# Weights and states of an eight-core hybrid decoder layer, laid out block by block on the host

## The chip, the cores and the metric

The kernel runs on the 8 cores of one Trainium2 chip, four cores on each of two dies. Every core handles one prompt and sixteen short sample sequences, and loads all the weights for itself. The metric is the device time of one execution in microseconds, taken on the slowest core. What the host does to the arrays before and after the launch is not in that time.

## The reference, cut to what matters

One decoder layer of width 1024 is evaluated for 8 prompts of 2048 tokens and for 128 sample sequences of 8 tokens that continue a stored recurrent state:

```
mod = silu(c) @ w_ada + b_ada                     # six sections of 1024: sh1 sc1 g1 sh2 sc2 g2
h = rmsnorm(x) * (1 + sc1) + sh1
z = h @ w_in                                      # 3072 columns: q f i g u v, 512 each
oa, s_new = hgrn2_mixer(zq, zf, zi, zg, ..., s0)  # recurrence with a state of 4 x 128 x 128 per sequence
ob, v_rows = chunk_mlp_mixer(zu, zv, ...)         # w_spatial, 128 positions a chunk
x = x + g1 * rmsnorm(concat(oa, ob) @ w_out)
h2 = rmsnorm(x) * (1 + sc2) + sh2
x = x + g2 * rmsnorm((silu(h2 @ w_gate) * (h2 @ w_up)) @ w_down)
```

The outputs are x, the states s_new of prompts and samples, and the rows v of the last chunk.

## The kernel before, in words

The program is written for each engine by hand, and semaphores tie the engines together (the class `Events`; `at` posts, `by` and `all` name what is waited for). The tokens of a core are 17 tiles of 128: prompt tiles 1 to 16 in groups of four, and tile 0, the 16 sample sequences of 8 tokens.

TensorE's order is one list (`pe_order`). First come the transposes of group 1's normed tokens, and between them the two `ada` sections that give the first modulation. Then come the projections of group 1 with `w_in` (`f`, `q`, then `zi`, `zv`, `zu`, `zg`), and rounds R = 8 to 24, each of which carries one tile through the recurrence, the spatial mixer and `project_out`. The sixteen quarters of the other four `ada` sections are multiplied two ahead of round 8 and two in each of rounds 8 to 14. Rounds 20 to 24 hold the sample tile; in rounds 21 to 24 the 16 stored states are updated, four a round (`seq`). These rounds already carry the first 16 gate and up units; the others follow, then the down projection of tiles 1 to 8, and the gate, up and down work of the other nine tiles.

Weights are float32 in HBM and bfloat16 in SBUF, and the cast is done by the transfer. All of them are issued by POOL (GpSimd) on its queue, called software_dynamic in the profile, between POOL's other instructions:

- `load_ada` (L1385): four chunks of 512 columns at the program's start, then `load_quarter` (L1388): sixteen blocks of 256 columns.
- `load_pair` (L1534) brings F and Q of `w_in` in four halves of 256 columns, then comes `norm_rstd("0")` on POOL, on which the first transposes wait, and then `load_cols` (L1537) brings I, V, U and G, 512 columns each.
- `w_out` in one transfer (L1559).
- `blocks_upto` (L1518): 88 blocks of `w_gate` and `w_up`, 128 columns each, into a ring of eight places; a block is loaded again for the second half of the tiles. `load_down` (L1605): 22 blocks of 128 rows.

SP (SyncE) issues everything without a cast on its own queue, hardware_dynamic, in the order of its program: token tiles `xa` and `xr` (4 KB a row), the stores `x1d` and `yp`, the transposing transfers `ktok`, `oabT` and `hT`, and the states. `load_s0` (L1669) and `store_s0` (L1677) move a state of 128 x 512 floats in four places; the load of sequence j + 3 waits in SP's program until the store of sequence j - 1 has landed. ScalarE waits for each loaded state (`hSb`, L855), TensorE for that copy, VectorE updates the state in its place (L1231, L1235), and the store waits for that.

In HBM each weight is the reference's matrix, with a row of 6144, 3072, 1024 or 2816 floats, so the transfer of a block takes one short piece of a row for each of 8 row groups and each partition. The states are four separate 128 x 128 matrices.

Of the kernel before, what the change touches and what calls it, by code (L numbers as in the profile page):

```python
# [41 lines left out]
NRING = 8  # L42
# [134 lines left out]
def build_nc():  # L177
    nc = bass.Bass("TRN2", target_bir_lowering=False, dynamic_dma_scratch_size=8192)
    din = lambda n, s: nc.dram_tensor(n, s, F32, kind="ExternalInput").ap()
    dout = lambda n, s: nc.dram_tensor(n, s, F32, kind="ExternalOutput").ap()  # L180
    xp = din("xp", [SEQ, D]); xs = din("xs", [128, D]); s0 = din("s0", [NSAMP, 4, 128, 128])
    call = din("call", [17, D]); vecs = din("vecs", [128, 128]); wspat = din("wspat", [4, 128, 128])
    w_ada = din("w_ada", [D, 6 * D]); w_in = din("w_in", [D, 3072]); w_out = din("w_out", [D, D])
    w_gate = din("w_gate", [D, DFF]); w_up = din("w_up", [D, DFF]); w_down = din("w_down", [DFF, D])
    yp = dout("yp", [SEQ, D]); ys = dout("ys", [128, D]); o_sp = dout("o_sp", [4, 128, 128])
    o_ss = dout("o_ss", [NSAMP, 4, 128, 128]); o_vp = dout("o_vp", [128, 512]); o_vs = dout("o_vs", [128, 512])
# [3 lines left out]
    wada_v = w_ada.rearrange("(kc p) n -> p kc n", p=128)  # L190
    win_v = w_in.rearrange("(kc p) n -> p kc n", p=128)
    wout_v = w_out.rearrange("(kc p) n -> p kc n", p=128)
    wg_v = w_gate.rearrange("(kc p) n -> p kc n", p=128)
    wu_v = w_up.rearrange("(kc p) n -> p kc n", p=128)
# [5 lines left out]
    with ExitStack() as es:  # L200
# [21 lines left out]
        Sst = T("Sst", [128, 512], F32); Sbf = T("Sbf", [128, 512], BF16)  # L222
# [11 lines left out]
        scT = T("scT", [128, 8, 17], BF16)  # L234
# [20 lines left out]
        s0slot = [Gbc[:, 1, 0:512], Gbc[:, 1, 512:1024], gv[:], tg[:]]  # L255
# [5 lines left out]
        hS = hS_f.rearrange("p (k n) -> p k n", k=8)  # L261
# [4 lines left out]
        wsraw = mt[:, 0:512]; wtmp = mt[:, 512:1024]  # L266
# [5 lines left out]
        ada_at = {2: wO[:, 0:4096], 3: wO[:, 4096:8192], 0: qk[1][:, 0:4096], 1: hT1_f}  # L272
        adq_at = [qk[1][:, 0:2048], qk[1][:, 2048:4096]] + [(xS_b, Gbc1_b, hSb[:])[n % 3] for n in range(14)]
# [18 lines left out]
        buf_of = lambda g: (g - 1) % 2  # L292
# [26 lines left out]
        l_ada = [Ev("ld_ada%d" % sec, range(2), 16) for sec in range(2)]  # L319
# [3 lines left out]
        l_wo = Ev("ld_wo", [0], 16)  # L323
# [70 lines left out]
        wide = False  # L394
# [50 lines left out]
        def pe_program(e):  # L445
# [17 lines left out]
            def project(out, lhs, rhs):  # L463
                for kc in range(8):
                    i_ = e.matmul(out, lhsT=lhs(kc), rhs=rhs(kc), start=(kc == 0), stop=(kc == 7))  # L465
                return i_

            def ada(sec):
                b = take("ada", sec)
                e.wait_ge(*l_ada[sec].all())  # L470
                for half in range(2):
                    ch = sec * 2 + half
                    w = ada_at[ch].rearrange("p (k n) -> p k n", k=8)
                    for jj in range(4):
                        col = (half * 4 + jj) * 17
                        i_ = project(b[:, col:col + 17], lambda kc: w[:, kc, jj * 128:(jj + 1) * 128], lambda kc: scT[:, kc, :])
# [11 lines left out]
            def by_head(kind, g, h, out):  # L488
                if g == 0:
                    for hh in range(4):  # L490
                        i_ = project(out[:, hh * 128:(hh + 1) * 128], lambda kc: wI[:, kind, kc, hh * 128:(hh + 1) * 128], lambda kc: hS[:, kc, :])
# [880 lines left out]
        def pool_program(e):  # L1372
# [10 lines left out]
            e.tensor_copy(out=Rep8[:].rearrange("p (j i) -> p j i", i=8), in_=bc(ident[0:8, 0:8], [[0, 16], [1, 8]])).then_inc(*e_con.at("Rep8"))  # L1383

            def load_ada(ch):  # L1385
                e.dma_start(out=ada_at[ch].rearrange("p (k n) -> p k n", k=8), in_=wada_v[:, :, ch * 512:(ch + 1) * 512]).then_inc(*l_ada[ch // 2].at(ch % 2))

            def load_quarter(n):  # L1388
                sec, k = QUARTERS[n]
                c0 = sec * D + k * 256  # L1390
# [159 lines left out]
            for i in (1, 2, 3, 4):  # L1550
                if i == 2:
                    norm_rstd("1")
                value_rstd(i)
                value_gain(i)
                if i < 3:
                    load_quarter(2 * i - 2)
                    load_quarter(2 * i - 1)
                elif i == 3:
                    e.dma_start(out=wO[:].rearrange("p (k n) -> p k n", k=8), in_=wout_v).then_inc(*l_wo.at(0))  # L1559
                else:  # L1560
                    load_quarter(4)
                if i == 3:
                    keys(1)
# [78 lines left out]
        def sp_program(e):  # L1642
# [26 lines left out]
            def load_s0(j):  # L1669
                if j == 2:  # L1670
                    e.wait_ge(*e_vl.by(0))
                    e.wait_ge(*e_vr.by(0))
                elif j == 3:
                    e.wait_ge(*e_sg.by(0))
                e.dma_start(out=s0slot[j % 4].rearrange("p (h v) -> p h v", h=4), in_=s0[j].rearrange("h k v -> k h v")).then_inc(*l_s0[j % 4].at(j // 4))

            def store_s0(j):  # L1677
                e.wait_ge(*e_sn2.by(j))
                e.dma_start(out=o_ss[j].rearrange("h k v -> k h v"), in_=s0slot[j % 4].rearrange("p (h v) -> p h v", h=4)).then_inc(*s_ss[j % 4].at(j // 4))
                if j >= 1 and j + 3 < NSAMP:  # L1680
                    e.wait_ge(*s_ss[(j - 1) % 4].by((j - 1) // 4))
                    load_s0(j + 3)
# [27 lines left out]
            e.dma_start(out=wsraw.rearrange("p (h s) -> p h s", h=4), in_=wspat.rearrange("h t s -> t h s")).then_inc(*l_ws.at(0))  # L1710
# [153 lines left out]
```

## Time and profile before

| What | us |
|---|---|
| Median of 3 runs | 947.29 |
| The 3 runs | 950.42, 947.29, 941.27 |
| Span of the profiled execution, slowest core (core 0) | 944.7 |
| Spans of the 8 cores in it | 929.7 to 944.7 |
| PE busy in the span | 842.6 (89%) |
| DVE, ACT, POOL busy | 418.6, 297.4, 401.9 |

The span runs from the first to the last instruction of a core. The page tells no time of the profiled execution beside it; the median of the runs is 2.6 us above the span. PE is TensorE, PEld its weight loads, DVE is VectorE, ACT is ScalarE. The DMA share is the time of all transfer packets over the time of 16 DMA engines, and it can pass 1 where the packets of an engine overlap. A row of the windows gives, after the stretch and its length, the busy time of PE, PEld, DVE, ACT and POOL with the number of instructions, then TensorE's mean granted clock (1 is full speed), the DMA share and GB/s. The bytes of a casting transfer are the bfloat16 bytes that it writes; it reads twice as many.

### The profile page before, as it was taken

How to read it: one execution, taken by the hardware profiler on the slowest of the kernel's cores; microseconds unless marked ns; L12 is line 12 of the kernel's file. 1: busy time of each engine (PE TensorE's matmuls, PEld its weight loads, DVE VectorE, ACT ScalarE, POOL GpSimd, SP SyncE). 2: the span in 40 equal slices, each digit the busy share in tenths (PEclk: the TensorE clock that was granted, in tenths of full speed). 3: DMA queues.
4: the chain of work that ended last, by engine and by line, in shares of the span. 5: the costliest groups of instructions: out<-in, count | busy, mean ns of one | idle time of the engine just before them, and what ended most of it. 6: DMA issues, size and time to landing. Idle time of an engine off the chain costs nothing.

```text
span 944.7 us, 15187 instructions; the slowest of 8 cores (929.7 to 944.7 us)
## 1 busy us (share of the span) xinstructions
PE 842.6 (89%) x4750; PEld 421.9 (45%) x4836; DVE 418.6 (44%) x630; ACT 297.4 (31%) x614; POOL 401.9 (43%) x456
## 2 busy tenths in 40 slices
PE   0479879999899896778889999999999999999995
PEld 0334434554454464334344444444455555554442
DVE  1176356876989976777441422133322222211111
ACT  3145543446457455323222311112111111110110
POOL 4213545766768779535233552143422222202233
PEclk9988877888999999899999999999999999999998
DMA  9999994699544349979999499946587777701332
GB/s 177 153 152 200 131 207 62 124 172 170 117 106 169 85 79 194 201 185 208 195 191 154 66 146 157 140 122 182 182 110 68 67 68 68 67 1 45 113 111 89
DMA packets 198031, 123.69 MB, mean 131 GB/s; under 512 B 134449, under 2 KB 180657, under 8 KB 197954
## 3 DMA queue, kind: packets, MB, share of 16 engines
q0 software_dynamic: 124848, 49.82, 48.1%
q1 hardware_dynamic: 73106, 72.89, 29.0%
q8 instruction: 42, 0.69, 0.3%
q14 instruction: 35, 0.29, 0.1%
HBM read 139.86 MB, written 22.81 MB: 172 GB/s over the span
## 4 chain that ended last, share of the span: by engine, by line
PE 69%; DMA 12%; DVE 7%; issue 6%; POOL 2%; SPq 2%; ACT 2%; POOLq 0%; DVEq 0%; ACTq 0%
PE pp L465 45%; PE pp L633 17%; DMA wI<-w_in 4%; PE pp L496 3%; DMA o_ss<-gv 2%; DMA xa<-xp 2%; DVE xa L1034 1%; DMA oabT<-oab 1%; PE pp L655 1%; DMA o_ss<-Gbc 1%; PE pp L589 1%; DMA gv<-s 1%; DVE Pi L1104 1%; DVE Sst L1150 1%; DVE Pb L1082 1%
## 5 line engine op out<-in xcount | busy, mean ns | idle before, releaser
L465 PE MATMUL pp<-hT,qk 128*128 128x512 bf16 x855 | 200.1, 386 | 7.0 <-DVE wI L1244 3.3
L465 PE MATMUL pp<-wI,hT 128*128 128x512 bf16 x506 | 131.9, 420 | 6.7 <-DMA wI<-w_in 4.6
L465 PEld LDWEIGHTS pp<-hT,qk 128*128 128x128 bf16 x880 | 85.7, 99 | 106.6 <-issue 13.2
L728 ACT ACTIVATE junk<-pp 128x128 bf16<-128x128 f32 (+1 forms) x102 | 53.5, 524 | 203.9 <-PE pp L633 132.5
L1508 POOL TENSOR_TENSOR xr<-mt,xr 128x1024 f32<-128x1024 f32 x34 | 82.6, 2430 | 40.4 <-DVE mt L1212 33.9
L1212 DVE SCALAR_TENSOR_TENSOR mt<-pp,rm,Gbc 128x1024 f32<-128x1024 f32 x34 | 42.5, 1251 | 124.2 <-POOL rm L1405 124.1
L465 PEld LDWEIGHTS pp<-wI,hT 128*128 128x128 bf16 x512 | 53.9, 106 | 79.8 <-issue 54.4
L1244 DVE TENSOR_TENSOR wI<-Pi,pp 128x512 bf16<-128x512 f32 x45 | 30.9, 687 | 127.0 <-ACT Pi L884 127.0
L1244 DVE TENSOR_TENSOR wI<-Pb,pp 128x512 bf16<-128x512 f32 x43 | 29.6, 688 | 122.0 <-ACT Pb L884 122.0
L1530 POOL DMA_DIRECT2D qk<-w_gate x33 | 30.2, 914 | 123.4 <-PE pp L465 123.4
L465 PE MATMUL pp<-wO,oabT 128*128 128x512 bf16 x266 | 68.0, 413 | 8.7 <-DMA oabT<-oab 8.0
L884 ACT ACTIVATE Pi<-pp 128x512 f32<-128x512 f32 (+1 forms) x55 | 29.6, 538 | 128.0 <-PE pp L465 128.0
L1403 POOL TENSOR_SCALAR rm<-ssm 128x1 f32<-128x1 f32 x34 | 8.1, 237 | 141.8 <-ACT junk L728 141.0
L633 PE MATMUL pp<-vx,wI 128*128 128x512 bf16 x282 | 67.1, 379 | 0.3
L496 PE MATMUL pp<-hT,wI 128*128 128x512 bf16 x237 | 64.1, 422 | 2.2 <-issue 0.4
L884 ACT ACTIVATE Pb<-pp 128x512 f32<-128x512 f32 (+1 forms) x55 | 29.0, 526 | 116.6 <-PE pp L465 116.6
L633 PE MATMUL pp<-wO,wI 128*128 128x512 bf16 x251 | 59.9, 379 | 0.3
L1104 DVE RECIPROCAL Pi<-Pb 128x512 f32<-128x512 f32 x17 | 56.9, 3345 | 0.0
L655 PE MATMUL pp<-ident,xa 128*128 128x128 f32 x160 | 26.0, 321 | 26.5 <-DVE xa L1034 20.2
L465 PEld LDWEIGHTS pp<-wO,oabT 128*128 128x128 bf16 x272 | 27.9, 105 | 43.1 <-issue 24.8
L633 PEld LDWEIGHTS pp<-vx,wI 128*128 128x128 bf16 x288 | 28.2, 98 | 34.0
L465 PE MATMUL pp<-hT,vst 128*128 128x512 bf16 x172 | 41.4, 379 | 0.2
(256 smaller groups left out, 1282.3 us busy)
## 6 DMA issues: line engine op xcount, KB each, us to landing
x1d<-xr SPq DMA_DIRECT2D x17, 512.0 KB, 4.2
xr<-x1d SPq DMA_DIRECT2D x17, 512.0 KB, 3.4
qk<-w_gate POOLq DMA_DIRECT2D x33, 256.0 KB, 7.1
xa<-xp SPq DMA_DIRECT2D x16, 512.0 KB, 10.7
xr<-xp SPq DMA_DIRECT2D x16, 512.0 KB, 6.8
xa<-x1d SPq DMA_DIRECT2D x16, 512.0 KB, 5.5
yp<-xr SPq DMA_DIRECT2D x16, 512.0 KB, 2.6
qk<-w_up POOLq DMA_DIRECT2D x22, 256.0 KB, 8.4
```

Source lines behind the costliest of these rows:

```text
L465: i_ = e.matmul(out, lhsT=lhs(kc), rhs=rhs(kc), start=(kc == 0), stop=(kc == 7))
L496: i_ = e.matmul(out, lhsT=wI[:, kind, kc, h * 128:(h + 1) * 128], rhs=hT[:, buf_of(g), kc, :], start=(kc == 0), stop=(kc == 7))
L589: i_ = e.matmul(pp[3][:, half * 512:(half + 1) * 512], lhsT=(selP if n % 2 == 0 else selS)[:], rhs=grow[n][0:17, half * 512:(half + 1) * 5 ...
L633: i_ = e.matmul(pr[:, half * 512:(half + 1) * 512], lhsT=act_at(j, part, c0, 128), rhs=wd_at[j][:, half * 512:(half + 1) * 512], start=(j ...
L655: i_ = e.transpose(out=out[:, t * 128:(t + 1) * 128], in_=xa[:, t, c * 128:(c + 1) * 128], identity=ident[:])
L728: e.activation(out=junk[:, 0:n], in_=src, func=AF.Square, scale=scale, accum_out=acc).then_inc(*out_ev[0].at(out_ev[1]))
L884: e.activation(out=tf[n % 2][:, 0:w], in_=bank(fills["gu", u][0][0])[:, 0:w], func=AF.Silu).then_inc(*e_si.at(u))
L1104: e.reciprocal(out=Pi[:], in_=Pb[:]).then_inc(*e_Pi.at((g, h)))
L1212: e.scalar_tensor_tensor(out=mt[:], in0=pr[:, :], scalar=rm[:, 0:1], in1=Gbc[:, smp, :], op0=ALU.mult, op1=ALU.mult).then_inc(*e_mt.at((ki ...
L1244: e.tensor_tensor(out=act_at(u[1], u[2], 0, n), in0=tf[k % 2][:, 0:n], in1=bank(fills["gu", u][0][1])[:, 0:n], op=ALU.mult).then_inc(*e_ac ...
L1508: e.tensor_tensor(out=xr[:, b, :], in0=mt[:], in1=xr[:, b, :], op=ALU.add).then_inc(*(e_x1 if kind == "m" else e_y).at(i))
L1530: e.dma_start(out=ring[k % NRING].rearrange("p (k n) -> p k n", k=8), in_=(wg_v if w == "gate" else wu_v)[:, :, j * 128:(j + 1) * 128]).th ...
```

## The change

The host hands the weights over in blocks: `w_ada` as 24 blocks of 256 columns, `w_in` as six kinds, `w_out` as one, `w_gate` and `w_up` as 22 each. Within a block all that one partition gets lies in one contiguous run. The states and `w_spatial` are handed over with the 4 heads of a partition side by side, and the output states come back like that and are put in order on the host. The transfers follow, and name pieces of 512 floats (2 KB) inside each run. In SBUF the F and Q kinds of `w_in` now lie in two halves of 256 columns, and an `ada` chunk in two blocks of 256; the matmuls that read them take their 128 columns at other addresses. No engine's instructions change their order.

```diff
-    w_ada = din("w_ada", [D, 6 * D]); w_in = din("w_in", [D, 3072]); w_out = din("w_out", [D, D])
-    w_gate = din("w_gate", [D, DFF]); w_up = din("w_up", [D, DFF]); w_down = din("w_down", [DFF, D])
+    w_ada = din("w_ada", [24, 128, 2048]); w_in = din("w_in", [6, 128, 4096]); w_out = din("w_out", [128, 8 * D])
+    w_gate = din("w_gate", [NJ, 128, D]); w_up = din("w_up", [NJ, 128, D]); w_down = din("w_down", [DFF, D])
...
+        wI_k = lambda kind: wI_f[:, kind * 4096:(kind + 1) * 4096]
+        head_w = lambda kind, h, kc: wI_k(kind)[:, (h // 2) * 2048 + kc * 256 + (h % 2) * 128:(h // 2) * 2048 + kc * 256 + (h % 2) * 128 + 128]
...
-                    i_ = e.matmul(out, lhsT=wI[:, kind, kc, h * 128:(h + 1) * 128], rhs=hT[:, buf_of(g), kc, :], start=(kc == 0), stop=(kc == 7))
+                    i_ = e.matmul(out, lhsT=head_w(kind, h, kc), rhs=hT[:, buf_of(g), kc, :], start=(kc == 0), stop=(kc == 7))
...
-                e.dma_start(out=ada_at[ch].rearrange("p (k n) -> p k n", k=8), in_=wada_v[:, :, ch * 512:(ch + 1) * 512]).then_inc(*l_ada[ch // 2].at(ch % 2))
+                e.dma_start(out=ada_at[ch].rearrange("p (q k n) -> p q k n", q=2, k=4), in_=w_ada[2 * ch:2 * ch + 2].rearrange("q p (k n) -> p q k n", k=4)).then_inc(*l_ada[ch // 2].at(ch % 2))
...
-                e.dma_start(out=adq_at[n].rearrange("p (k n) -> p k n", k=8), in_=wada_v[:, :, c0:c0 + 256]).then_inc(*l_adq[n % 5].at((sec, k)))
+                e.dma_start(out=adq_at[n].rearrange("p (k n) -> p k n", k=4), in_=w_ada[sec * 4 + k].rearrange("p (k n) -> p k n", k=4)).then_inc(*l_adq[n % 5].at((sec, k)))
...
-                    e.dma_start(out=ring[k % NRING].rearrange("p (k n) -> p k n", k=8), in_=(wg_v if w == "gate" else wu_v)[:, :, j * 128:(j + 1) * 128]).then_inc(*l_blk[k % NRING].at((sg_, j, w)))
+                    e.dma_start(out=ring[k % NRING].rearrange("p (k n) -> p k n", k=2), in_=(w_gate if w == "gate" else w_up)[j].rearrange("p (k n) -> p k n", k=2)).then_inc(*l_blk[k % NRING].at((sg_, j, w)))
...
-                e.dma_start(out=wI[:, k], in_=win_v[:, :, WCOL[k]:WCOL[k] + 512]).then_inc(*l_win[k].at(0))
+                e.dma_start(out=wI_k(k).rearrange("p (k n) -> p k n", k=8), in_=w_in[k].rearrange("p (k n) -> p k n", k=8)).then_inc(*l_win[k].at(0))
...
-                    e.dma_start(out=wO[:].rearrange("p (k n) -> p k n", k=8), in_=wout_v).then_inc(*l_wo.at(0))
+                    e.dma_start(out=wO[:].rearrange("p (k n) -> p k n", k=16), in_=w_out.rearrange("p (k n) -> p k n", k=16)).then_inc(*l_wo.at(0))
...
-                e.dma_start(out=s0slot[j % 4].rearrange("p (h v) -> p h v", h=4), in_=s0[j].rearrange("h k v -> k h v")).then_inc(*l_s0[j % 4].at(j // 4))
+                e.dma_start(out=s0slot[j % 4], in_=s0[j]).then_inc(*l_s0[j % 4].at(j // 4))
...
-                e.dma_start(out=o_ss[j].rearrange("h k v -> k h v"), in_=s0slot[j % 4].rearrange("p (h v) -> p h v", h=4)).then_inc(*s_ss[j % 4].at(j // 4))
+                e.dma_start(out=o_ss[j], in_=s0slot[j % 4]).then_inc(*s_ss[j % 4].at(j // 4))
```

The built programs show the shapes that the transfers carry: partitions, then pieces, then floats of a piece. POOL's first weight transfers before:

```order
L1386 DMA wO<-w_ada 128x8x512 x2
L1386 DMA qk<-w_ada 128x8x512
L1386 DMA hT<-w_ada 128x8x512
L1395 MEMSET onesb 128x1
L1396 MEMSET nhalf 128x4
L1397 MEMSET PK 128x128
L1398 MEMSET Sst 128x512
L1399 MEMSET vst 128x512
L1535 DMA wI<-w_in 128x8x256 x4
L1403 TENSOR_SCALAR rp<-ssp 128x4
L1405 TENSOR_TENSOR rp<-rp,nhalf 128x4
L1538 DMA wI<-w_in 128x8x512 x4
```

The same place of the changed program:

```order
L1382 DMA wO<-w_ada 128x2x2048 x2
L1382 DMA qk<-w_ada 128x2x2048
L1382 DMA hT<-w_ada 128x2x2048
L1390 MEMSET onesb 128x1
L1391 MEMSET nhalf 128x4
L1392 MEMSET PK 128x128
L1393 MEMSET Sst 128x512
L1394 MEMSET vst 128x512
L1530 DMA wI<-w_in 128x2048 x4
L1398 TENSOR_SCALAR rp<-ssp 128x4
L1400 TENSOR_TENSOR rp<-rp,nhalf 128x4
L1533 DMA wI<-w_in 128x4096 x4
```

The first gate and up blocks on POOL, in round 20, before:

```order
L1508 TENSOR_TENSOR xr<-mt,xr 128x1024
L1530 DMA qk<-w_gate 128x8x128
L1530 DMA qk<-w_up 128x8x128
L1530 DMA qk<-w_gate 128x8x128
L1530 DMA qk<-w_up 128x8x128
```

The same place of the changed program:

```order
L1503 TENSOR_TENSOR xr<-mt,xr 128x1024
L1525 DMA qk<-w_gate 128x1024
L1525 DMA qk<-w_up 128x1024
L1525 DMA qk<-w_gate 128x1024
L1525 DMA qk<-w_up 128x1024
```

The order is the same, and the shapes differ: neighbouring pieces of a run are joined when the program is built, so the 2 KB pieces that the source names do not stand in it. A quarter of `w_ada` is 128 x 2048, `w_out` 128 x 8192, and a state 128 x 512 where it was 128 x 4 x 128.

## Rows read from the trace of the kernel before

**Rows 1.** Windows of the span: us, PE, PEld, DVE, ACT, POOL, clock, DMA, GB/s.

```profile
0.00:68.00 68.00, 27.85 (x235) 18.32 (x238) 21.78 (x30) 20.04 (x33) 20.03 (x36) 0.99 1.08 161
68.00:110.00 42.00, 41.03 (x189) 19.80 (x191) 22.51 (x35) 19.99 (x35) 19.04 (x25) 0.79 1.10 169
110.00:140.00 30.00, 20.27 (x137) 9.84 (x137) 16.58 (x32) 14.15 (x31) 11.57 (x13) 0.74 1.07 204
...
236.00:360.00 124.00, 116.87 (x759) 63.59 (x770) 109.31 (x163) 69.22 (x155) 91.70 (x97) 0.97 0.46 119
360.00:420.00 60.00, 41.03 (x271) 22.15 (x275) 42.17 (x64) 23.20 (x60) 30.77 (x35) 0.86 1.04 180
420.00:477.00 57.00, 49.14 (x291) 23.53 (x295) 31.92 (x55) 16.08 (x34) 27.48 (x30) 0.97 1.32 218
477.00:600.00 123.00, 119.39 (x551) 55.31 (x561) 33.39 (x50) 30.34 (x53) 47.16 (x61) 0.99 1.07 131
```

**Rows 2.** The chain of work that ended last: start us, us, what.

```profile
11.75 15.56 issue
...
29.68 37.96 DMA wI<-w_in
...
111.92 22.73 DMA xa<-xp
...
367.77 10.85 DMA oabT<-oab
...
430.73 11.63 DMA o_ss<-gv
...
443.85 9.64 DMA o_ss<-Gbc
...
455.53 11.47 DMA o_ss<-gv
467.06 7.95 DMA gv<-s
```

**Rows 3.** Timeline, 0 to 70 us: start us, us, engine, operation.

```profile
3.30 2.04 POOL L1386 DMA_DIRECT2D wO<-w_ada  x2
...
8.84 2.91 POOL L1535 DMA_DIRECT2D wI<-w_in  x3 [0.54 <-POOL vst L1399]
...
27.33 0.89 POOL L1535 DMA_DIRECT2D wI<-w_in  x1 [15.58 <-issue]
...
41.89 1.01 PE L465 MATMUL pp<-scT,qk 128*128 128x17 bf16 x32 [4.16 <-DMA hT<-w_ada]
```

**Rows 4.** DMA queues, 18 to 30 us: packets, MB, share of 16 engines.

```profile
q0 software_dynamic: 1992, 2.01, 116.4%
```

**Rows 5.** DMA queues, 39 to 48 us: packets, MB, share of 16 engines.

```profile
q0 software_dynamic: 2780, 1.43, 128.9%
```

**Rows 6.** DMA queues, 545 to 590 us: packets, MB, share of 16 engines.

```profile
q0 software_dynamic: 18073, 6.84, 135.5%
```

**Rows 7.** DMA queues, 356 to 358 us.

```profile
q1 hardware_dynamic: 208, 0.79, 103.9%
```

**Rows 8.** DMA queues, 374 to 381 us.

```profile
q0 software_dynamic: 2319, 0.58, 98.1%
q1 hardware_dynamic: 1889, 0.46, 62.6%
```

**Rows 9.** DMA queues of the page, whole span.

```profile
q0 software_dynamic: 124848, 49.82, 48.1%
q1 hardware_dynamic: 73106, 72.89, 29.0%
```

**Rows 10.** DMA issues: count, KB each, median us to landing.

```profile
o_ss<-Gbc SPq DMA_DIRECT2D x8, 256.0 KB, 8.2
...
oabT<-oab SPq DMA_TRANSPOSE x17, 4.8
...
o_vp<-Pi SPq DMA_DIRECT2D x1, 256.0 KB, 4.0
```

More of the change, by code:

```diff
@@ L180, in build_nc @@
     dout = lambda n, s: nc.dram_tensor(n, s, F32, kind="ExternalOutput").ap()
[L181 to L186 removed]
+    xp = din("xp", [SEQ, D]); xs = din("xs", [128, D]); s0 = din("s0", [NSAMP, 128, 512])
+    call = din("call", [17, D]); vecs = din("vecs", [128, 128]); wspat = din("wspat", [128, 512])
+    w_ada = din("w_ada", [24, 128, 2048]); w_in = din("w_in", [6, 128, 4096]); w_out = din("w_out", [128, 8 * D])
+    w_gate = din("w_gate", [NJ, 128, D]); w_up = din("w_up", [NJ, 128, D]); w_down = din("w_down", [DFF, D])
+    yp = dout("yp", [SEQ, D]); ys = dout("ys", [128, D]); o_sp = dout("o_sp", [128, 512])
+    o_ss = dout("o_ss", [NSAMP, 128, 512]); o_vp = dout("o_vp", [128, 512]); o_vs = dout("o_vs", [128, 512])
     x1d = nc.dram_tensor("x1d", [17, 128, D], F32).ap()
@@ L189, in build_nc @@
     yp_t = yp.rearrange("(n p) d -> n p d", p=128)
[L190 to L194, printed above, removed]
     x_of = lambda i: xs if i == 0 else xp_t[i - 1]
@@ L472, in ada @@
                     ch = sec * 2 + half
[L473 removed]
+                    w = ada_at[ch].rearrange("p (q k n) -> p q k n", q=2, k=8)
                     for jj in range(4):
                         col = (half * 4 + jj) * 17
[L476 removed]
+                        i_ = project(b[:, col:col + 17], lambda kc: w[:, jj // 2, kc, jj % 2 * 128:(jj % 2 + 1) * 128], lambda kc: scT[:, kc, :])
                 i_.then_inc(*e_ada.at(sec))
@@ L490, in by_head @@
                     for hh in range(4):
-                        i_ = project(out[:, hh * 128:(hh + 1) * 128], lambda kc: wI[:, kind, kc, hh * 128:(hh + 1) * 128], lambda kc: hS[:, kc, :])
+                        i_ = project(out[:, hh * 128:(hh + 1) * 128], lambda kc: head_w(kind, hh, kc), lambda kc: hS[:, kc, :])
                     return i_
@@ L1534, in load_pair @@
             def load_pair(kind, p):
-                e.dma_start(out=wI[:, kind, :, p * 256:(p + 1) * 256], in_=win_v[:, :, WCOL[kind] + p * 256:WCOL[kind] + (p + 1) * 256]).then_inc(*l_win[kind, p].at(0))
+                e.dma_start(out=wI_k(kind)[:, p * 2048:(p + 1) * 2048].rearrange("p (k n) -> p k n", k=4), in_=w_in[kind, :, p * 2048:(p + 1) * 2048].rearrange("p (k n) -> p k n", k=4)).then_inc(*l_win[kind, p].at(0))
             def load_cols(k):
-                e.dma_start(out=wI[:, k], in_=win_v[:, :, WCOL[k]:WCOL[k] + 512]).then_inc(*l_win[k].at(0))
+                e.dma_start(out=wI_k(k).rearrange("p (k n) -> p k n", k=8), in_=w_in[k].rearrange("p (k n) -> p k n", k=8)).then_inc(*l_win[k].at(0))
             load_pair(F_, 0)
@@ L1709, in sp_program @@
             e.wait_ge(*e_ada.by(0))
-            e.dma_start(out=wsraw.rearrange("p (h s) -> p h s", h=4), in_=wspat.rearrange("h t s -> t h s")).then_inc(*l_ws.at(0))
+            e.dma_start(out=wsraw, in_=wspat).then_inc(*l_ws.at(0))
             for k, (dst, row) in enumerate(((lng, R_LNG), (lnb, R_LNB))):
@@ L1767, in sp_program @@
             e.wait_ge(*e_st.by(16))
-            e.dma_start(out=o_sp.rearrange("h k v -> k h v"), in_=Sst[:].rearrange("p (h v) -> p h v", h=4)).then_inc(*s_sp.at(0))
+            e.dma_start(out=o_sp, in_=Sst[:]).then_inc(*s_sp.at(0))
             mixed_transposed(0)
@@ L1838 @@
     vec[R_BS:R_BS + 4] = f(b_spatial)[0]
-    shared = {"vecs": vec, "wspat": f(w_spatial)[0], "w_ada": f(w_ada)[0], "w_in": f(w_in)[0], "w_out": f(w_out)[0],
-              "w_gate": f(w_gate)[0], "w_up": f(w_up)[0], "w_down": f(w_down)[0]}
+    cols = lambda w, n: f(w.reshape(8, 128, w.shape[1] // n, n).transpose(2, 1, 0, 3).reshape(w.shape[1] // n, 128, 8 * n))
+    pairs = cols(f(w_in)[0][:, 0:1024], 256).reshape(2, 2, 128, 2048).transpose(0, 2, 1, 3).reshape(2, 128, 4096)
+    wide = cols(f(w_in)[0][:, 1024:3072], 512)
+    win = f(np.stack([pairs[1], pairs[0], wide[0], wide[3], wide[1], wide[2]]))
+    shared = {"vecs": vec, "wspat": f(f(w_spatial)[0].transpose(1, 0, 2).reshape(128, 512)), "w_ada": cols(f(w_ada)[0], 256), "w_in": win,
+              "w_out": cols(f(w_out)[0], D)[0], "w_gate": cols(f(w_gate)[0], 128), "w_up": cols(f(w_up)[0], 128), "w_down": f(w_down)[0]}
+    heads_last = lambda a: np.ascontiguousarray(a.reshape(-1, 128, 4, 128).transpose(0, 2, 1, 3))
     in_maps = []
@@ L1857 @@
     y_s = np.concatenate([R[c]["ys"].reshape(NSAMP, 8, D) for c in range(NCORES)], 0)
-    s_p = np.stack([R[c]["o_sp"] for c in range(NCORES)], 0)[None]
-    s_s = np.concatenate([R[c]["o_ss"] for c in range(NCORES)], 0)[None]
+    s_p = heads_last(np.stack([R[c]["o_sp"] for c in range(NCORES)], 0))[None]
+    s_s = heads_last(np.concatenate([R[c]["o_ss"] for c in range(NCORES)], 0))[None]
     v_p = np.stack([R[c]["o_vp"].reshape(128, 4, 128) for c in range(NCORES)], 0)[None]
```

4 lines of the change are left out of this document (1 added, 3 removed).

## The prediction

> **What bounds the kernel now.** I read the windows first [rows 1]. The reader is to see in how many microseconds of each stage PE, the busiest engine, did nothing: 68.00 - 27.85 = 40.2 us in the first 68; 1.0 from 68 to 110; 9.7 from 110 to 140; 7.1 of 124 from 236 to 360; then 19.0 and 7.9 in the two stretches from 360 to 477; 3.6 from 477 to 600. From 600 on PE is dense. The last number but one of those rows is the DMA share: about 1.1 up to 140 us and 1.0 to 1.3 from 360 to 600, but 0.46 from 236 to 360, where VectorE is the busy one (109.3 of 124). So PE stands idle where the transfers are saturated, in two places: the start and the rounds that hold the states.
>
> The chain of waits, read second, names them [rows 2]. In the start it is a POOL issue (15.56 us), the wait for `w_in` (37.96) and that for the third group of prompt tiles, `xa` (22.73). From 360 to 477 it is one transposing transfer `oabT` (10.85), three stores of states (11.63, 9.64, 11.47) and one load of a state (7.95). Everything else of weight in that chain is PE itself.
>
> The timeline of the start, read third, shows why POOL stands still [rows 3]: it issues four `ada` chunks and three `w_in` halves, and the fourth half only 15.58 us later, at 27.33, with no engine to wait for. Seven transfers of 1024 pieces found room, the eighth did not. `norm_rstd("0")` stands behind it in POOL's program. But that is not the last wait there: PE multiplies the last `ada` chunks at 41.89, when they land [rows 3].
>
> **The change part by part.** *Packets.* By the built program a casting transfer moves one run for each partition, two for an `ada` chunk. POOL's queue now has 124,848 packets [rows 9], which the code gives exactly: 88 x 1024 gate and up, 28 x 1024 `w_ada`, `w_in` and `w_out` (4 chunks, 16 quarters, 8 of `w_in`; `w_out` makes 29 x 1024 in all), 22 x 128 `w_down`, and 16 completions for each of 139 transfers. After it is 88 x 128, 4 x 256, 25 x 128, 22 x 128 and 2,224, together 20,528. If the 2 KB pieces held, it would be 48,048. SP's queue loses 34 x 384 of its 73,106 packets (16 loads and 16 stores of states, `w_spatial`, the prompt's state).
>
> *What a packet costs a saturated queue.* Reads are twice the bytes shown. Pieces of 1 KB written: 2 x 2.01 MB in 12 us = 335 GB/s [rows 4]. Pieces of 512 B: 2 x 1.43 / 9 = 318 [rows 5]. Pieces of 256 B, with some `w_down` between: 2 x 6.84 / 45 = 304 [rows 6]. So the byte rate hardly follows the size; the count alone buys little. No row shows casting runs of 8 to 32 KB. Nearest are copies in 4 KB pieces without a cast, 0.79 / 2 = 395 GB/s [rows 7]. The rate after lies between 294 (below) and 395; I take 335, since the cast stays and 1 KB is the largest cast piece seen alone.
>
> *The start.* Up to the end of the wait for `xa` at 134.65 us the code asks for 8.4 MB of `ada` chunks, 12.6 of `w_in`, 5.2 of quarters, 4.2 of `w_out`, and 8.1 of tokens and small tables: 38.5 MB in the 131 us since POOL's first issue [rows 2, 3], 294 GB/s. At 335 that takes 115 us, a gain of 16; at 395 it takes 97.5, a gain of 33; at 294 the gain is 0. POOL's stop goes, as 12 transfers have 2,048 packets where 7,168 fitted. Late next is the landing of the last `ada` chunk, which only the byte rate moves, then `w_in` I, then `xa`. I take 12 of the 16, because part of the lost rate is that the 16 engines don't finish together, and no row says that longer runs mend this. The term is 12, with ends 0 and 33.
>
> The Trainium skill, HBM Reference, Specifications (TRN2), gives an effective bandwidth of about 358 GB/s for each core when both cores of a pair stream. By it the start could not gain more than 131 - 38.5/358, an estimate of 23.5 us. The saturated 335 [rows 4] keep below that figure; the 395 [rows 7] were reached in 2 us only.
>
> *The states.* Each load and store of 256 KB has 512 pieces of 512 B and after it 128 of 2 KB. That very form is there once: the store `o_vp`, 256 KB as 128 x 512 floats, lands in 4.0 us, a store of a state in 8.2 [rows 10]. Where POOL's queue is full the two queues share each engine packet by packet, 2319 to 1889 in 7 us [rows 8], so a state's 32 packets on an engine wait for about 32 of POOL's; after, 8 wait for at most 8. With the chain's pieces at 4.0 us, three stores give back 32.7 - 12.0 = 20.7, the load 4.0, and `oabT` at its median of 4.8 [rows 10] 6.0: together 30.7. PE can't take so much: it was idle for 26.8 us of these 117, and in the stage ahead, without saturated transfers, it was still idle for 7.1 of 124, or 6.7 of 117. That leaves 20.1. I take 18, as SP's program stays in one order and a store still stands behind a transposing transfer. The ends are 6 (only `oabT`) and 26.8 (all idle time).
>
> *The other stages.* From 477 to 600 PE idles 3.6; I take 2, with ends 0 and 3.6. From 140 to 360 and from 600 on I take 0: PE or VectorE cover the transfers. Were that cover gone, a round's two quarters would be seen; that is the slower rival below. The matmuls keep number, size and order and read 128 neighbouring columns as before: 0. POOL's 139 issues take about 1 us each, three in 2.91 [rows 3]; shorter ones are off the path: 0. The clock of 0.86 between 360 and 420 and 0.74 to 0.79 from 68 to 140 [rows 1] stands beside PE's idle stretches; what it gives back I leave in the ranges.
>
> *Sum.* 12 + 18 + 2 = 32 us. The span is 944.7, so 912.7 after it; the median of the runs is 2.6 above the span, so 915.
>
> **The rivals.** *The start stays* (bytes bound it): 335 is all that the engines and HBM give, and the losses between engines remain. For it: three piece sizes within 10% of one rate [rows 4 to 6]. Against it: POOL's stop is real [rows 3]. Start 2, states 18, rest 2: 925.
>
> *Both places gain their upper half.* For it: 395 GB/s without a cast [rows 7], and 8 packets where 32 queued. Start 26, states 22, rest 3: 51 us, 896.
>
> *The wait in the states changes hands*: SP's one order, ScalarE's copy of each state and four places bind in place of the landing. For it: the load of state j + 3 still waits for the store of j - 1. Against it: two landings of 4 us are well under what a cycle takes now. Start 12, states 6, rest 1: 928.
>
> *The change does little*: longer packets keep engines as busy as more of them did, and the transfers move beside other work: start 2, states 3: 942, within the noise.
>
> *Slower: SP's small packets behind POOL's long ones.* The two queues take turns [rows 8]; a packet of a quarter is 8 KB read where it was 1 KB, so a transposing transfer in rounds 8 to 14 may have to wait out all of the round's two quarters, 2.1 MB or 6.3 us at 335. Seven rounds make 44 us where nothing hides them. Against it: from 140 to 360 the chain has no long transfer [rows 2], and a backlog is now waited for at 1:1 as well. It decides the sign once `oabT` in these rounds lands more than 4.6 us later than now (32 / 7). At the full price: 912.7 + 44 + 2.6 = 959.
>
> The Trainium skill, DMA: Bandwidth & Descriptors, Queues, rings and completion order, says that an engine changes the queue only at packet boundaries, with 9 to 17 descriptors typical of a packet. By that, a quarter's 8 runs on an engine would go in one turn, and the full price would hold. The nearly even counts [rows 8] look more like single turns; no run here shows it for long runs.
>
> **How the numbers follow.** My forecast (905 to 921) has 0.38, the start stays 0.18, both upper halves 0.16, the wait changes hands 0.12, little 0.09, slower 0.07. About 1% of the median, 9.5 us, is what a measurement of this kernel can tell from no change. Faster by more than that (below 937.8): the first four but a little of the fourth, 0.83. Within 1%: the fifth and that little, 0.10. Slower: 0.07. The range leaves out the slower case and the outer part of "both upper halves": 888 to 938; the extremes of the terms alone, 63 and 6 us, would give 884 and 941.
>
> **What would show it right or wrong.** In the changed profile POOL's queue has about 20,500 packets (48,000 if 2 KB pieces hold). POOL issues its fourth half of `w_in` without the stop, and `rp` comes near 20 us. The last `ada` chunk lands a few us before 41.89 and the wait for `xa` ends near 122, not 134.65. States are stored in about 4 us, and from 360 to 477 the stretch is some 18 us shorter, with a DMA share below 1. The forecast is wrong if the saturated read rate stays at 335 and PE's idle time before 140 us with it, if `oabT` lands later in rounds 8 to 14, or if the stores land fast and PE waits as long for something else.

## The result and the profile after

| | before | changed |
|---|---|---|
| Median of 20 runs, us | 944.99 | 938.80 |
| Ratio, with its 95% interval | | 0.993 [0.9912, 0.9948] |
| Span of the profiled execution, slowest core | 944.7 (core 0) | 937.3 (core 5) |

The medians are 6.2 us apart where 32 were forecast, and the ratio lies within 1% of no change. In four of the 20 runs of either kernel some cores showed a lower granted clock and the time was 3 to 12% longer; the ratio and the means over cores further down leave such runs out.

The packets came out as worked out: 20,528 on POOL's queue, and on SP's 60,050 [rows 9].

```profile
q0 software_dynamic: 20528, 49.82, 34.1%
q1 hardware_dynamic: 60050, 72.89, 27.3%
```

The windows of the slowest core, core 5 (us, PE, PEld, DVE, ACT, POOL, clock, DMA share, GB/s), stand against [rows 1]:

```profile
0.00:68.00 68.00, 35.32 (x274) 21.92 (x275) 23.78 (x32) 23.69 (x40) 17.28 (x36) 0.92 0.98 175
68.00:110.00 42.00, 31.74 (x172) 16.69 (x170) 21.42 (x35) 16.94 (x30) 18.20 (x25) 0.88 0.81 156
110.00:140.00 30.00, 17.66 (x127) 9.06 (x125) 16.44 (x32) 13.12 (x29) 10.81 (x14) 0.77 0.90 189
140.00:236.00 96.00, 83.30 (x575) 42.81 (x574) 72.71 (x111) 47.40 (x110) 58.21 (x70) 0.95 0.72 133
...
360.00:420.00 60.00, 44.49 (x258) 23.04 (x257) 44.83 (x65) 23.00 (x55) 30.59 (x33) 0.89 0.77 196
420.00:477.00 57.00, 51.42 (x307) 24.82 (x306) 32.78 (x54) 15.53 (x33) 19.47 (x27) 0.94 0.90 215
477.00:600.00 123.00, 119.98 (x564) 55.50 (x563) 30.49 (x44) 29.39 (x52) 37.71 (x61) 1.00 0.78 130
```

The reader is to see PE's idle time. In the first 68 us it fell from 40.2 to 32.7. From 68 to 110 it rose from 1.0 to 10.3 and from 110 to 140 from 9.7 to 12.3: 55.3 us before 140 where it was 50.9. The start gave its gain back within itself. From 360 to 477 idle time fell from 26.8 to 21.1.

These rows compare two cores with different clocks, so idle time alone doesn't tell how far the work had come. Before the change core 0 was granted a mean clock of 0.79 from 68 to 110 us and again from 140 to 236, and was busy for 94.42 of those 96 us:

```profile
140.00:236.00 96.00, 94.42 (x560) 47.13 (x568) 69.62 (x111) 45.60 (x105) 61.85 (x70) 0.79 0.75 129
```

Cores 2 and 5 of the same execution were granted 0.94 from 68 to 110 and idled 54.2 and 53.3 us before 140. The first issue of the store `x1d`, in round 8, marks how far the work had come: on the mean of the eight cores it was at 163.0 us before and at 162.1 after. By this mark the start gained 0.9 us.

The chain of waits (start us, us, what) shows what took the gain. It answers to [rows 2]:

```profile
3.51 19.95 DMA xa<-xp
26.33 33.56 DMA wI<-w_in
63.57 24.90 DMA xa<-xp
106.20 19.11 DMA ktok<-kf
...
202.22 14.17 DMA x1d<-xr
217.44 5.97 DMA oabT<-oab
...
354.89 9.38 DMA o_vp<-Pi
...
391.94 6.08 DMA tg<-s
...
423.13 8.00 DMA o_ss<-Gbc
431.19 10.88 DMA Gbc<-s
```

All but one of these are SP's transfers. The wait for `w_in` is still there, 33.56 for 37.96; two groups of tokens, the transposed keys `ktok` and a store of `x1d` have come beside it. In the timeline, against [rows 3], POOL's stop is gone, all four halves of `w_in` going out at once, and the last `ada` chunks are multiplied 2.8 us earlier:

```profile
8.21 2.27 POOL L1530 DMA_DIRECT2D wI<-w_in  x4 [0.56 <-POOL vst L1394]
24.93 0.23 POOL L1398 TENSOR_SCALAR rp<-ssp 128x4 f32<-128x4 f32 x1 [14.45 <-ACT junk L724]
39.11 1.01 PE L461 MATMUL pp<-scT,qk 128*128 128x17 bf16 x32 [5.13 <-DMA hT<-w_ada]
```

The median landings (count, KB each, us), against [rows 10]:

```profile
xa<-xp SPq DMA_DIRECT2D x16, 512.0 KB, 19.3
...
Gbc<-s SPq DMA_DIRECT2D x8, 256.0 KB, 7.3
o_ss<-Gbc SPq DMA_DIRECT2D x8, 256.0 KB, 5.2
...
o_ss<-gv SPq DMA_DIRECT2D x4, 256.0 KB, 6.4
...
o_vp<-Pi SPq DMA_DIRECT2D x1, 256.0 KB, 9.4
```

Last, the spans of the eight cores. They were 929.7 to 944.7 before; now the cores of three pairs of neighbours (2 and 3, 4 and 5, 6 and 7) are 16 to 18 us apart:

```profile
core 0: 929.3 us, clock 0.963
core 1: 919.6 us, clock 0.977
core 2: 914.7 us, clock 0.974
core 3: 932.4 us, clock 0.961
core 4: 921.6 us, clock 0.970
core 5: 937.3 us, clock 0.958
core 6: 917.5 us, clock 0.966
core 7: 935.1 us, clock 0.958
```

### The profile page after: what moved, and what is told of

Same layout as the page of the kernel before. It is cut to its first block, busy times and chain, and to the rows that moved or that the text cites. A ratio compares the mean times of both kernels' runs of the same rounds, so it can differ in the third digit from the quotient of the medians.

```text
span 937.3 us, 15273 instructions; the slowest of 8 cores (914.7 to 937.3 us)
## 1 busy us (share of the span) xinstructions
PE 826.9 (88%) x4836; PEld 416.8 (44%) x4836; DVE 421.9 (45%) x630; ACT 297.6 (32%) x614; POOL 363.3 (39%) x456
## 3 DMA queue, kind: packets, MB, share of 16 engines
q0 software_dynamic: 20528, 49.82, 34.1%
q1 hardware_dynamic: 60050, 72.89, 27.3%
## 4 chain that ended last, share of the span: by engine, by line
PE 61%; DMA 17%; DVE 10%; issue 5%; POOL 3%; ACT 2%; SPq 1%; POOLq 0%; DVEq 0%; ACTq 0%
PE pp L461 39%; PE pp L629 17%; DMA xa<-xp 5%; DMA wI<-w_in 4%; PE pp L492 2%; DMA ktok<-kf 2%; DVE Pi L1100 2%; DMA x1d<-xr 2%; DVE xa L1030 1%; DMA Gbc<-s 1%; DMA o_vp<-Pi 1%; DVE Pb L1078 1%; DMA o_ss<-Gbc 1%; DVE Sst L1146 1%; DMA hT<-xa 1%
## 5 line engine op out<-in xcount | busy, mean ns | idle before, releaser
L461 PE MATMUL pp<-wI,hT 128*128 128x512 bf16 x512 | 118.1, 385 | 5.4 <-DVE qk L1117 3.3
L461 PEld LDWEIGHTS pp<-wI,hT 128*128 128x128 bf16 x512 | 50.4, 99 | 68.5 <-issue 12.3
L1525 POOL DMA_DIRECT2D qk<-w_gate x33 | 18.6, 565 | 138.6 <-PE pp L461 138.6
L724 ACT ACTIVATE junk<-xa 128x1024 bf16<-128x1024 f32 x32 | 33.7, 1054 | 30.6 <-DMA xa<-xp 23.9
```

The source lines that it names most:

```text
L724: e.activation(out=junk[:, 0:n], in_=src, func=AF.Square, scale=scale, accum_out=acc).then_inc(*out_ev[0].at(out_ev[1]))
```

## The experiments

Three readings were to be told apart. *Bytes*: the start is bound by what is read, so the weights' layout is worth nothing there. *Turns*: the two queues take turns by pieces and not by bytes, so SP's transfers wait longer behind POOL's longer runs. *Pairs*: one core of a pair gains what its neighbour loses. Every kernel below computes the whole layer. In the table, mean and slowest are those of a run's eight cores, averaged over the runs, and "apart" is the mean distance between cores 0 and 1, 2 and 3, 4 and 5, 6 and 7. Each group of four shared a chip and the runs of before that head it.

| kernel | ratio to before [95%] | mean, us | slowest, us | apart, us |
|---|---|---|---|---|
| before | | 942.0 | 949.0 | 6.9 |
| e1 states only | 0.9915 [0.9893, 0.9937] | 937.0 | 940.4 | 3.5 |
| e2 weights only | 0.999 [0.9964, 1.0015] | 937.1 | 947.7 | 12.9 |
| e3 all weights in 2 KB pieces | 0.987 [0.9841, 0.9898] | 929.0 | 936.4 | 7.6 |
| e4 states, gate and up | 0.990 [0.988, 0.9921] | 933.2 | 939.3 | 6.3 |
| before | | 942.7 | 949.3 | 6.6 |
| e5 the change again | 0.9946 [0.9914, 0.9977] | 932.4 | 944.1 | 13.3 |
| e6 w_out later | 1.0064 [1.0032, 1.0095] | 942.9 | 955.8 | 14.6 |
| e7 w_out later, 2 KB pieces | 0.9883 [0.9858, 0.9908] | 932.1 | 938.7 | 5.3 |
| e8 quarters and w_out in 2 KB | 0.9845 [0.9817, 0.9873] | 928.7 | 934.9 | 5.5 |
| before | | 941.7 | 947.9 | 6.3 |
| e9 w_out in 2 KB | 0.9949 [0.9916, 0.9983] | 932.1 | 943.5 | 11.7 |
| e10 quarters in 2 KB | 0.9898 [0.986, 0.9937] | 929.3 | 938.5 | 8.0 |
| e11 e8 with V, U, G in 2 KB | 0.9838 [0.9785, 0.9891] | 925.0 | 932.0 | 7.8 |
| e12 e8 with gate, up in 2 KB | 0.9861 [0.9827, 0.9894] | 928.7 | 935.0 | 5.7 |
| before | | 942.5 | 949.5 | 6.9 |
| e13 e9, first quarters later | 1.0057 [1.0028, 1.0086] | 943.4 | 955.3 | 11.5 |
| e14 w_out, two quarters in 2 KB | 0.9919 [0.9885, 0.9953] | 929.1 | 941.5 | 14.1 |
| e15 e8 again | 0.9847 [0.9811, 0.9884] | 928.9 | 934.7 | 5.1 |
| e16 e11 again | 0.9794 [0.9758, 0.9829] | 923.5 | 929.7 | 5.4 |

**e1, e2 and e4: parts of the change alone.** e1 takes of the diff only the lines on the states, `w_spatial` and the prompt's state; e2 only those on the weights; e4 is e1 with the gate and up blocks. The core of e1, against before (one of its lines, the rest is cut):

```diff
-                e.dma_start(out=o_ss[j].rearrange("h k v -> k h v"), in_=s0slot[j % 4].rearrange("p (h v) -> p h v", h=4)).then_inc(*s_ss[j % 4].at(j // 4))
+                e.dma_start(out=o_ss[j], in_=s0slot[j % 4]).then_inc(*s_ss[j % 4].at(j // 4))
```

> Only the states, w_spatial and the prompt's state are laid out contiguously; every weight stays as before. Two theories of why 32 us came out as 6. 'Bytes': the start is bound by the bytes that are read, so the weights' layout is worth nothing there, and the whole gain is that of the states: 939 +- 3 us, as the whole change, and the stretch from the store o_vp to the first store of yp shrinks by some 9 us as it did there. 'Turns': longer runs do speed POOL's queue, but SP's transfers wait longer behind them and give it back: then without long runs the states alone gain their 9 us or more: 932 to 936 us. If the states are not what gained, it stays at 945.

> Only the weights are laid out in blocks; states, w_spatial and the prompt's state stay as before. 'Bytes': 945 +- 3 us, no change, with the wait for the second group of xa as long as in the whole change (about 25 us). 'Turns': 945 to 950, gain and loss in balance or worse. If the gate and up blocks, and not the states, gave the 9 us after round 20, 938.

> The states and the gate and up blocks as in the change; w_ada, w_in and w_out as before, so up to round 20 POOL's queue is that of before. 'Bytes': 939 +- 3, since the start gained nothing. 'Turns': 930 to 935, since the start and the rounds 8 to 14 lose nothing to long runs. If the new start did gain, slower than the change: 943 or more.

The states alone gain 949.0 - 940.4 = 8.6 us on the slowest core, more than the whole change does (5.2 in e5); 5.0 of it is in the mean, and the rest is that neighbours come closer, 3.5 us apart for 6.9. With gate and up the slowest core gains 9.7. The weights alone give the slowest core nothing, within 0.4%. So far that is what "bytes" expects, but the weights do move the mean, by 942.0 - 937.1 = 4.9 us, and they set neighbours 12.9 us apart. "Bytes" has no room for that.

**e3: pieces held apart.** In HBM 16 unused floats follow each 512, so that pieces of 2 KB can't be joined:

```diff
-    ... w_out = din("w_out", [128, 8 * D])
+    ... w_out = din("w_out", [128, 16, 528])
...
-    ... in_=w_out.rearrange("p (k n) -> p k n", k=16)).then_inc(*l_wo.at(0))
+    ... in_=w_out[:, :, 0:512]).then_inc(*l_wo.at(0))
```

> The whole change, but each piece of 512 floats is followed by 16 unused floats in HBM, so that pieces of 2 KB stay apart and POOL's queue has 48,048 packets and not 20,528. 'Turns': SP's transfers wait behind 2 KB and not 8 to 32 KB, so the long waits (x1d at 14 us, ktok at 19, o_vp at 9) shrink to the values of before (6, 11 and 4), and the time falls to 930 or below. 'Bytes': the waits stay, and the time is that of the whole change, 939 +- 3.

Measured 0.987, over three runs: better than the change in its own comparisons (0.993, and 0.9946 in e5), and on the slowest core 4.0 us under the states alone, though the two intervals touch. `ktok` lands in 10.1 to 13.1 us at its longest on each core, where the change takes 17.3 to 19.6: as "turns" has it. The 930 of its forecast wasn't reached.

**e5 to e8.** e5 is the change on the chip of the next three. e6 and e7 issue `w_out` in round 8, with long runs and with all pieces of 2 KB; e8 keeps long runs in the first four chunks of `w_ada`, in `w_in` and in the gate and up blocks, and holds pieces of 2 KB apart in the quarters and `w_out`, as in e3:

```diff
-                elif i == 3:
-                    e.dma_start(out=wO[:] ...
...
+                if R == 8:
+                    e.dma_start(out=wO[:] ...
```

> The change itself, run beside the next three on one chip. Expected 0.993 of before on the slowest core as at first, a mean over the cores about 15 us under that of before, and the cores of a pair (0 and 1, 2 and 3, 4 and 5, 6 and 7) some 13 us apart where they are 7 apart before.

> The change, with the load of w_out (4.2 MB read) issued in round 8 after the keys of tile 2, so after the first transposed keys have landed, and not during the values of tile 3. From 100 to 130 us the code then asks for 4.2 of 11.4 MB less. 'Bytes' and 'turns' both expect the waits for ktok and for the third group of xa (19 to 22 us) to shrink by 4.2 MB / 335 GB/s = 12 us, unless w_out then comes late for round 9: 925 to 932 us. If the later rounds are only moved, or the start's wait has another cause, 937 as the change.

> The same later load of w_out, with all weights in pieces of 2 KB that stay apart. 'Turns': SP's transfers get more turns, so it is faster than with long runs by 4 to 8 us: 920 to 928. 'Bytes': as with long runs, 925 to 932. 'Pairs' (long runs let one core of a pair run ahead of its neighbour, and the time is that of the slowest core): the mean over the cores as with long runs, the slowest 3 to 6 us less.

> The change with long runs in the first four chunks of w_ada, in w_in and in the gate and up blocks, but pieces of 2 KB that stay apart in the 16 quarters and w_out, which are what POOL loads from 96 to 250 us. If the long runs of that stage set the cores of a pair apart and hold x1d for 14 us: pair difference back to 7 us and 0.987 of before, as with 2 KB throughout. If those of the first 100 us do it: still 13 us apart and 0.993.

e8 is 0.9845 where the change itself, on the same chip, is 0.9946: runs of 8 and 32 KB read, in place of pieces of 2 KB, cost 1%, and that in 10.5 of the 49.8 MB of POOL's queue (16 x 0.52 + 2.1). e6 missed, and shows why. POOL issues `w_out`, SP issues the keys of the next tile 0.2 us later, and these land after 23.9 us (timeline and chain of its slowest core, core 6):

```profile
129.40 0.64 POOL L1578 DMA_DIRECT2D wO<-w_out  x1
```

```profile
129.59 23.89 DMA ktok<-kf
```

The wait went with `w_out`'s runs. e7 missed its 920 to 932 too: PE waits for `w_out` itself, 17.2 to 19.6 us on every core from about 125 us on, so it can't be put off.

**e9 to e12: which runs.** e9 holds pieces of `w_out` alone apart, e10 those of the quarters alone; e11 adds the V, U and G columns to e8, e12 the gate and up blocks. Each is e3's edit on that tensor.

> The change with w_out alone in pieces of 2 KB that stay apart; the quarters keep their runs of 8 KB. 'Turns': ktok's 512 small pieces take their turns against the runs of w_out (32 KB read) as much as against the quarters' 8 KB; if w_out does the harm, ktok lands in 10 to 15 us and not 17 to 24, and the time is 0.985 of before, as with both short. If the quarters do it, 0.993 and 13 us between the cores of a pair.

> The change with the 16 quarters alone in pieces of 2 KB; w_out keeps its runs of 32 KB. The other half of the last: 0.985 and 5 us between the cores of a pair if the quarters' runs do the harm, 0.993 and 13 us if w_out's do. About half each if both do.

> As the kernel with short quarters and w_out, and the V, U and G columns of w_in in pieces of 2 KB as well; long are only the first four chunks of w_ada, the pairs and the I columns of w_in, and the gate and up blocks. 'Turns': the wait for the second group of xa (24 to 27 us behind V, U and G) falls to about 15, and the time goes from 0.985 to 0.975 of before if PE has nothing else to wait for there. 'Bytes': by 100 us the same bytes must have come whatever their order: 0.985.

> As the kernel with short quarters and w_out, and the gate and up blocks in pieces of 2 KB (two for each partition) as well. If the blocks' runs of 4 KB give back part of what the states gain (o_vp lands in 6 to 9 us, in 4 before), a little faster: 0.980 to 0.985. If fewer packets beside the states are what helps, slower by some 3 us: 0.988.

Where `w_out` has runs of 32 KB the longest landing of `ktok` is 18.3 to 20.5 us on the eight cores (e10), where it has 2 KB 9.3 to 14.6 (e9). But shortening only that gained nothing: the third group of `xa` takes the place, 18.9 to 21.5 us of PE's chain. Against the change (e5), short pieces gained nothing in `w_out` alone, 0.005 in the quarters alone and 0.010 in both, and brought neighbours from 13 to 12, 8 and 5.5 us. With intervals of 0.003 to 0.004 to each side, how the 0.010 is split isn't resolved: `w_out` alone has no part that shows, and that the quarters have one rests on e14 against e15 below. Gate and up made no difference that shows (e12). e11 was to decide between 0.975 ("turns") and 0.985 ("bytes"); its 0.9838 [0.9785, 0.9891] doesn't decide, and e16 below is the same kernel again.

**e13 to e16: which quarters.**

```diff
-                if i < 3:
-                    load_quarter(2 * i - 2)
-                    load_quarter(2 * i - 1)
+                if i == 2:
+                    for n in range(4):
+                        load_quarter(n)
```

That is e13, on e9. e14 has `w_out` and the first two quarters in 2 KB and the other fourteen long; e15 and e16 are e8 and e11 again.

> As the kernel with short w_out and long runs in the quarters (0.995 of before, 12 us between the cores of a pair), but the first two quarters are issued with the next two, after the second group of xa has landed, and no longer 20 us after that group's issue, while it is still under way. If the race of these two quarters' runs with the second group of xa sets the cores apart: about 0.985 and 6 us apart, with all runs still long. If it is the quarters of rounds 8 to 13: still 0.995 and 12 us apart.

> The same place from the other side: of the sixteen quarters only the first two, and w_out, are in pieces of 2 KB; the other fourteen keep runs of 8 KB. If the first two do the harm: 0.985 and 6 us apart. If those of rounds 8 to 13 do: 0.995 and 12 us apart.

> The kernel with all quarters and w_out short once more, on the chip of the two before, as their measure: 0.985 and 6 us apart.

> The kernel with V, U and G short too, once more on this chip: 'bytes' says 0.985 as the one before it; 'turns' 0.975 to 0.980, with the wait for the second group of xa gone from the chain, as at first.

The race of the first two quarters was not the cause. With it gone (e13) neighbours stay 11.5 us apart, and the time is worse, since POOL's queue now runs on into the keys of two tiles (waits of 12.5 and 19.9 us on its slowest core). With only those two short (e14) they are 14.1 us apart. So the fourteen later quarters do it. In e14 the waits of 14.2 to 15.7 us for the store `x1d` at about 200 us stand on cores 0, 2, 5 and 6, which are the slower ones of their pairs (933.4, 931.5, 928.7, 944.8 against 920.7, 918.1, 915.7, 924.1); core 7 waits 11.6 there, and cores 1, 3 and 4 don't wait. In e15, with all quarters short, `x1d` is still waited for there on cores 0, 3 and 4, for 10.1 to 11.4 us, and pairs are 5.1 us apart.

The profiles show where the distance opens. In the change neighbours issue the third `x1d` (at about 200 us) 4.2 us apart, the eighth (at about 294) 10.6 and end 15.2 apart; in e14 it is 3.6, 14.1 and 15.0, in e15 2.5, 2.1 and 4.7. So most of it opens in the rounds whose quarters are loaded, the rest behind them.

e16 is the best version, 930.85 against 951.59 us, and 934.7 - 929.7 = 5.0 us faster on the slowest core than e15, over five runs of each. These are the longest waits up to 200 us in the chain of its slowest core, core 4:

```profile
3.22 19.18 DMA xa<-xp
26.27 44.56 DMA wI<-w_inp
...
109.22 19.98 DMA xa<-xp
...
198.43 10.93 DMA x1d<-xr
```

The wait for the second group of `xa` is gone from it, and from the chains of the other seven cores, and the one for the columns of `w_in` is longer (44.6 where the change has 33.6). Measured 0.9794, where "turns" had 0.975 to 0.980 and "bytes" 0.985. In the start this is what the change lacked: the first `x1d` is issued at 158.1 us on the mean of the cores, 4.9 us earlier than before.

## Why the prediction was wrong

**The start, forecast 12 us: this term failed.** Alone the weights gave 0.001 of 949, or 1 us, on the slowest core (4.9 on the mean). The packet count, the end of POOL's stop and the earlier last `ada` chunk came as stated, and the rate in the start did rise: by windows of core 5, 176 GB/s against 161 up to 60 us. From 60 to 100 us it was 155 against 178, as nothing was under way from 93.5 to 98.3 us. These are the queues of core 5 in the first 100 us, ahead of the change and after it:

```profile
q0 software_dynamic: 14694, 11.60, 89.6%
q1 hardware_dynamic: 2130, 5.12, 19.1%
```

```profile
q0 software_dynamic: 2539, 11.58, 72.1%
q1 hardware_dynamic: 1746, 5.12, 18.2%
```

A sixth of the packets, the same bytes. The step that failed is "At 335 that takes 115 us": it put the bytes of both queues into one sum at one rate and let the waits end with that sum, so the order in which the two queues' bytes come had no price. That order changed. On the mean of the eight cores POOL's last columns of `w_in` landed at 83.4 us where they had at 93.3, 9.9 us earlier and close to the forecast's 12. The second group of `xa` on SP's queue was issued 9.2 us earlier (its last copy at 64.0 for 73.2), but took 24.0 us to land where it had taken 13.5, and was there at 88.0 for 86.8. With V, U and G in 2 KB (e16) it landed in 15.0 us, at 80.8, and POOL's columns at 90.3. PE waited for SP's bytes in place of POOL's. `rp` was to come near 20 us and came at 24.93, behind an `xa` group of 19.95; the chain's last wait of the start, which was to end near 122, ended at 125.3, as a wait for `ktok`.

**How the turns go.** From 106 to 124 us the page's core moved this, first in the change, then in e15 (core 4):

```profile
q0 software_dynamic: 281, 2.50, 89.3%
q1 hardware_dynamic: 498, 0.17, 10.6%
```

```profile
q0 software_dynamic: 1900, 1.92, 77.9%
q1 hardware_dynamic: 924, 1.56, 35.4%
```

While long runs are queued, SP gets 0.17 of 2.67 MB. Its packets are then the small pieces of `ktok`, and while both queues are full, from 112 to 119 us, they and POOL's runs come one for one:

```profile
q0 software_dynamic: 67, 1.10, 98.2%
q1 hardware_dynamic: 65, 0.02, 1.8%
```

By these rows one of POOL's runs keeps an engine for 0.982 x 16 x 7 / 67 = 1.64 us and a piece of `ktok` for 0.03 us, an estimate; `ktok` has 32 pieces for each engine. In the 6 us from 124 on, with POOL's queue empty, SP alone moves 2.09 MB:

```profile
q0 software_dynamic: 3, 0.00, 0.4%
q1 hardware_dynamic: 628, 2.09, 96.3%
```

With pieces of 2 KB SP gets 1.56 of 3.48 MB in the same 18 us. The unused floats that hold the pieces apart also shift their addresses in HBM, and no run parts the two. But POOL's own bytes came no faster for it: for each us that an engine spent on its queue, 1.92 MB / (0.779 x 16 x 18) = 8.6 KB against 2.50 / (0.893 x 16 x 18) = 9.7 KB with long runs. That speaks for the turns, and not the addresses, as the cause.

The Trainium skill, DMA: Bandwidth & Descriptors, Queues, rings and completion order, has an engine drain a packet of 9 to 17 descriptors of one queue before it turns to the next. By that, a quarter's 8 runs would go in one turn. Here 67 of POOL's runs went beside 65 of SP's pieces, and in the packet records from 111.2 to 121 us 120 of 138 of SP's pieces start less than 0.03 us ahead of one of POOL's: single turns, and a share by pieces and not by bytes. The Trainium skill, Perfetto Trace Analysis, Optimizing DMA Performance, says that large descriptors are what matters where the engines bind. For the queue that has them that agrees (176 GB/s against 161 up to 60 us); for a kernel whose path runs through the other queue the measurement decides: e8 against e5.

**The states, forecast 18 us: right in kind, wrong in size.** They gave 8.6 us alone. The mis-sized step is the landing of 4.0 us, taken from `o_vp` [rows 10]. In the states-only kernel the rows are:

```profile
o_ss<-Gbc SPq DMA_DIRECT2D x8, 256.0 KB, 6.8
...
o_ss<-gv SPq DMA_DIRECT2D x4, 256.0 KB, 7.9
...
o_vp<-Pi SPq DMA_DIRECT2D x1, 256.0 KB, 7.0
```

Stores of `Gbc` went from 8.2 us to 6.8 here and 5.2 in the change, those of `gv` from 11.5 to 7.9 and 6.4; none came to 4.0. In PE's chain of the change the load of `Gbc` is a wait of 10.88 us where 4.0 was forecast. `o_vp`, with its form unchanged, landed in 7.0 us here and 9.4 in the change. So 4.0 was no price of the form. That it was the price of a moment with less beside it is likely, but no run tests it. PE's idle time from 360 to 477 fell by 26.8 - 21.1 = 5.7 where 18 were to go, which is the size of the rival in which that wait changes hands (6). From the issue of `o_vp` to that of the last store of a state the cores took 116.3 us on the mean where they had taken 124.0.

**477 to 600, forecast 2 us:** idle 3.6 became 3.0. **140 to 360, forecast 0:** idle from 236 to 360 went only from 7.1 to 6.6. From 140 to 236 it was 12.7 after the change; before it was 1.6 on core 0 at its low clock, and 9.5 and 8.3 on cores 2 and 5. At 200 us the store `x1d` became a wait of 14.2 us that the chain of before doesn't have [rows 2]. The forecast read that the low clock "stands beside PE's idle stretches"; from 68 to 110 us core 0 was at 0.79 and idle for only 1.0 us.

**The rivals.** Closest is "the change does little" (942). Its reason holds in part: as many bytes, moved by fewer packets. The terms of two rivals together, 2 for the start and 6 for the states, with 1 for the rest, would have given 944.7 - 9 + 2.6 = 938; none of them had both. The slower rival had the mechanism, SP's small packets behind POOL's long ones, but in the wrong place: `oabT`'s median didn't rise (4.0 where it was 4.8), while `ktok` beside `w_out` went to 19.1 us and `x1d` beside a round's two quarters to 14.2 on core 5. It costs about 1% (e8 against e5) and not 44 us. The forecast gave it 0.07 and left it out of the range.

**Pairs.** That the gain of the mean (942.7 - 932.4 = 10.3 us in e5) is halved on the slowest core (5.2) is shown, and that long runs in the fourteen later quarters set neighbours apart is shown by e14 against e15. Why isn't settled. One observation bears on it: in the change, the same four `xa` copies of 512 KB run at about 200 us with no packet of POOL's queue beside them, on core 2 (194 to 197 us) and on core 5 (201 to 204 us):

```profile
q1 hardware_dynamic: 318, 1.17, 101.9%
```

```profile
q1 hardware_dynamic: 215, 0.82, 87.3%
```

1.17 MB in 3 us is 391 GB/s, 0.82 is 272; on cores 6 and 3 it is 354 and 281. What holds the slower two back is not on POOL's queue. The Trainium skill, HBM Reference, Specifications (TRN2), has the two cores of a pair share their HBM, with about 425 GB/s for one that streams alone and about 358 when both do. The 272 and 281 are under both figures, so an even share alone doesn't give them. The traces of two cores have no common clock here, and no run has one core of a pair idle, so it stays open whether the neighbour's transfers hold a core back.

## What to carry to other kernels

Where two DMA queues are full at once, as here, the length of a run sets the share: long runs on one queue starve the other. So lengthen them only on the queue that the path waits for, and cap those that run beside small or transposing transfers (here 2 KB: 0.985 against 0.995). A transfer's landing read in one row holds for what ran beside it, so price a changed transfer by bytes in its own stage. And on a metric of the slowest core, look at the spread of the cores: a gain of the mean can go into the spread.

## What the runs showed of the hardware that was not expected

That two full queues take turns piece by piece, 67 to 65 in 7 us though one's pieces were some 16 KB and the other's 0.3, so that the queue of small pieces moved 0.02 of 1.12 MB; and that neighbouring cores of one program come 13 us apart with long runs in the quarters and 5 us apart with pieces of 2 KB, at the same bytes.
